# A first token mixer that multiplies unnormed columns: the root mean square enters where values, low-rank input, queries and keys are read

## The chip, the cores and the metric

The kernel runs on one core of a Trainium2 chip. The metric is device time in microseconds (us) from start to end of one execution; 0.2% of it, about 2.8 us, is what a measurement of this kernel can tell from no change. A core has a matrix engine (TensorE, PE in the views; its weight loads are PEld), a vector engine (VectorE, DVE), an engine for functions of one operand (ScalarE, ACT), a general engine (GpSimd, POOL) and SyncE (SP), which issues most transfers. Matmuls write to eight banks of 512 float32 columns; everything else lives in on-chip memory of 128 partitions. The engines run side by side, each through its own list in order, and wait for each other on semaphores.

## The reference

A decoder trunk of two layers on 256 tokens of 1024 channels, float32. Each layer norms x, mixes tokens, adds, norms again, mixes channels (dense SwiGLU in the first layer, top-2-of-8 experts in the second), adds. What the change touches is the beginning of the first layer:

```python
def rmsnorm(x, g):
    y = x * lax.rsqrt(jnp.mean(x * x, axis=-1, keepdims=True) + EPS)
    return y * g

def token_mixer(hn, w_in, w_a2, b_a, ...):          # hn = rmsnorm(x, ln1_g[l])
    p = hn @ w_in                                   # 1024 x 6672
    xc, gb_c, gc_c, q, k, v, g_out, a_low, gate_a, gate_b = split(p)
    log_a = log_sigmoid(a_low @ w_a2 + b_a) / 16    # gates of the linear attention
    b = cumsum(log_a) within chunks of 64 tokens    # exp(b) weighs q and k
    ...
```

The root mean square is one number for a token. A product of `x * g` with any columns of `w_in` is therefore the wanted product, but for a factor of each token that can be multiplied in later.

## The kernel before

Every float32 product is made of three matmuls of rounded parts: an operand is split into a high part (ScalarE copies it with rounding: `w_hi`, `xt_hi`) and a low part (VectorE subtracts: `w_lo`, `xt_lo`), and hi·hi, hi·lo and lo·hi are summed in a bank. Weights come by SP's queue in chunks of 1 MiB into a ring of six raw slots; each chunk is two *pieces* of 1024 columns per partition. `split` (L541 on ScalarE, L815 on VectorE) makes a piece's parts; `until(q)` does so for all pieces up to q, `after(chunk)` up to six pieces past a chunk. Where `until` and `after` stand in an engine's code thus fixes the order in which weight pieces and other work alternate there; nothing reorders them later.

The first mixer of `trunk` begins like this. SP's queue loads x (two halves of 512 KB) and the four parts of the value weights, then the chunks of the further units: q, k, xc0, xc1, and so on (`WIN`). ScalarE and VectorE sum the squares of x, GpSimd takes the root (`root`), VectorE multiplies x by it and by the norm's weights (`scaled`, into `hn`), TensorE turns `hn` (`transposes`), ScalarE and VectorE split what was turned (`norm_transposed`, `turned_low`). TensorE then makes the values (`value_pass`, pieces 0 to 3), the low-rank input (`low_rank`), from it z (the two matmuls of L1735), and then unit by unit q (pieces 4, 5), k (pieces 6, 7), xc0 (pieces 8, 9) and the rest (`win`, `channels`). A unit is 48 matmuls of 256 columns. Beside q and k, VectorE and ScalarE turn z into the cumulated gates b (zz, abs, Exp, Ln, zz again, two scans), and GpSimd starts on b as soon as it is there (L1521 to L1524). GpSimd also issues its own transfers behind the two roots: the low-rank weights, small tables and the constants.

Of the kernel before, what the change touches and what calls it, by code (L numbers as in the profile page):

```python
# [15 lines left out]
F32 = mybir.dt.float32  # L16
# [8 lines left out]
P = 128  # L25
D = 1024
SEQ = 256
# [57 lines left out]
N_TURNED = 10  # L85
# [51 lines left out]
K_TRI, K_ONE, K_IOTA, K_RESET = (K_BASE + P * n for n in range(4))  # L137
K_LVL = K_RESET + SEQ
# [33 lines left out]
def trunk(nc, x_d, ln1_d, w_in_d, w_al_d, w_a2_d, small_d, gla_g_d, w_br_d, w_out_d, ln2_d, fg_d, fu_d, fd_d,  # L172
          w_r_d, eg_d, eu_d, ed_d, fin_d, const_d, out_d):
    with ExitStack() as ctx:
# [41 lines left out]
        y_out, y_back = gain[:, 0:GROUPS * QW], area[:, 4608:4608 + D].bitcast(F32)  # L216
        al_both = area[:, 4096:4096 + DEPTH * KT * 2 * RANK].rearrange("p (l k r) -> p l k r", l=DEPTH, k=KT)
# [30 lines left out]
        one_row = carve(3072 + DEPTH * KT * RANK, P)[0:1, :]  # L248
# [5 lines left out]

        sg = carve(KEPT + 2048, 512)
        hf = carve(KEPT + 2560, 2, 512)
        rt = carve(KEPT + 3584, 512)
        square_out = [carve(KEPT + 2560, 512), carve(KEPT + 3072, 512)]
        perm = carve(KEPT + 2048, TB, SLOTS)
# [34 lines left out]
        rs = sb("rs", [P, TB])  # L294
        oss = sb("oss", [P, TB, HEADS])
# [15 lines left out]
        gain_in, gain_spread = sem("gain_in"), sem("gain_spread")  # L311
# [84 lines left out]
        NORM_TURNED = [N_TURNED * (n // 2) + 6 * (n % 2) for n in range(4)]  # L396

# [8 lines left out]
        def _(sp):  # L406
# [13 lines left out]
            def load_gain(n, src):  # L420
                sp.wait_ge(hn_done, 4 * n)
                sp.dma_start(gain[:, :], src.partition_broadcast(P)).then_inc(gain_in, 16)

            sp.dma_start(gain[0:1, :], ln1_d[0:1, :]).then_inc(gain_in, 16)
            sp.dma_start(x[:, 0, :], x_d[0, 0:P, :]).then_inc(x_in[0], 16)
# [7 lines left out]
            for part, landed in ((0, first_in[0]), (1, raw_in[0]), (2, first_in[1]), (3, raw_in[1])):  # L433
                dst = raw(part // 2, part % 2 * PIECE, PIECE).rearrange("p (k n) -> p k n", k=2)
                sp.dma_start(dst, rows(w_in_d[0], 2 * part, 2, C_V, 512)).then_inc(landed, 16)
                if part == 0:
                    sp.dma_start(x[:, 1, :], x_d[0, P:2 * P, :]).then_inc(x_in[1], 16)
# [58 lines left out]
            def free_main(i, n):  # L496

                m = ITEM * i + n
                if m < WORK_SLOTS:
                    sp.wait_ge(turned, N_TURNED + 6)  # L500
# [22 lines left out]
            for n in range(2 * TB):  # L523
                t, cols = n // 2, slice(512 * (n % 2), 512 * (n % 2) + 512)
                sp.wait_ge(hn_done, 4 * 4 + n + 1)
# [5 lines left out]
        def _(act):  # L531
# [33 lines left out]
            def norm_squares(n, parts, done=0):  # L565


                for p in parts:
# [7 lines left out]
                    junk = square_out[p % 2] if n == 3 else hn[:, p // 2, cols]  # L576
# [11 lines left out]
            for l in range(DEPTH):  # L588
# [6 lines left out]
                if l == 0:  # L595
                    norm_squares(0, (0,))
                    until(1)
                    norm_squares(0, (2, 3))
                    norm_transposed(0, (0,))
                    until(2)  # L600
                    norm_transposed(0, (1,))
                    until(3)
                    norm_transposed(0, (2,))
                    until(4)
                    norm_transposed(0, (3,))
# [14 lines left out]
                def value(t, l=l):  # L620
                    src = full(l, f"v{t}")
                    nc.scalar.copy(halves(v[:, t:t + 1, :]), unturned(src[:, :])).then_inc(v_done, 1)
# [3 lines left out]
                nc.scalar.activation(la[:, :, :], la[:, :, :], ACT.Ln, bias=1.0).then_inc(log_done, 1)  # L626
                after(0)
# [5 lines left out]
                after(2)  # L633
                src = full(l, "q")
                nc.scalar.mul(halves(qT[:, :, :]), unturned(src[:, :], HP), DK ** -0.5).then_inc(q_done, 1)
# [169 lines left out]
        def _(dve):  # L805
# [37 lines left out]
            def scaled(n, p):  # L843
# [3 lines left out]
                if n == 0:  # L847
                    if p < 2:
                        dve.wait_ge(gain_spread, p + 1)
# [1344 lines left out]
```

## Time and profile before

| | us |
|---|---|
| median of 3 runs (1409.5 to 1410.38) | 1409.87 |
| the profiled execution, its own time | 1410.52 |
| span from its first to its last instruction | 1408.7 |
| TensorE busy in the span | 1397.2 |
| VectorE busy | 440.0 |
| ScalarE busy | 301.4 |
| GpSimd busy | 135.1 |

The rows of the trace stand in a section of their own below. Their views: the page (sums over the span), waits (who waited for whom), the timeline (instructions in order of time; several alike in a row are one row with xcount, and its us then is from the first's start to the last's end), windows (sums over a stretch), groups by line, and transfers with the time from issue to landing. Time counts from the span's start.

### The profile page before, as it was taken

How to read it: one execution, taken by the hardware profiler on the slowest of the kernel's cores; microseconds unless marked ns; L12 is line 12 of the kernel's file. 1: busy time of each engine (PE TensorE's matmuls, PEld its weight loads, DVE VectorE, ACT ScalarE, POOL GpSimd, SP SyncE). 2: the span in 40 equal slices, each digit the busy share in tenths (PEclk: the TensorE clock that was granted, in tenths of full speed). 3: DMA queues.
4: the chain of work that ended last, by engine and by line, in shares of the span. 5: the costliest groups of instructions: out<-in, count | busy, mean ns of one | idle time of the engine just before them, and what ended most of it. 6: DMA issues, size and time to landing. Idle time of an engine off the chain costs nothing.

```text
span 1408.7 us, 34725 instructions
## 1 busy us (share of the span) xinstructions
PE 1397.2 (99%) x16039; PEld 873.6 (62%) x16039; DVE 440.0 (31%) x724; ACT 301.4 (21%) x425; POOL 135.1 (10%) x167
## 2 busy tenths in 40 slices
PE   9999999999999999999999999999999999999997
PEld 7999999999999983353353354354344344344344
DVE  6775775555777563110110110110110110110121
ACT  6554454444646430000000000000000000000000
POOL 2650000000363000000000000000000000000000
PEclk9999999999999999999999999999999999999999
DMA  9755556665565448999999999999999999999995
GB/s 326 255 180 180 180 182 207 196 207 186 174 203 200 175 176 341 417 419 419 417 418 419 417 419 414 410 420 414 413 419 411 408 422 407 409 421 413 421 419 203
DMA packets 132014, 462.73 MB, mean 328 GB/s; under 512 B 8531, under 2 KB 66545, under 8 KB 117538
## 3 DMA queue, kind: packets, MB, share of 16 engines
q1 hardware_dynamic: 126290, 449.87, 82.0%
q0 software_dynamic: 2448, 7.94, 1.5%
q8 instruction: 124, 2.03, 0.6%
q10 hardware_dynamic: 3136, 2.75, 0.6%
q14 instruction: 16, 0.13, 0.0%
HBM read 455.68 MB, written 4.86 MB: 327 GB/s over the span
## 4 chain that ended last, share of the span: by engine, by line
PE 97%; DVE 1%; issue 0%; DMA 0%; ACT 0%; POOL 0%; SPq 0%; POOLq 0%; DVEq 0%
PE banks L1602 95%; PE banks L1765 1%; DMA x<-in_x_dram 0%; DVE w_lo L819 0%; PE banks L1637 0%; DVE mem L855 0%; DVE mem L1115 0%; DVE mem L1078 0%; PE banks L1861 0%; PE banks L1735 0%; DVE xt_lo L862 0%; POOL ors L1555 0%; PE banks L1798 0%; ACT mem L577 0%; ACT xt_hi L585 0%
## 5 line engine op out<-in xcount | busy, mean ns | idle before, releaser
L1602 PE MATMUL banks<-mem 128*32 128x448 f32 (+2 forms) x11712 | 880.6, 462 | 0.2
L1602 PEld LDWEIGHTS banks<-mem 128*32 128x32 f32 (+1 forms) x11712 | 383.9, 110 | 494.4 <-issue 376.6
L819 DVE TENSOR_TENSOR w_lo<-mem,w_hi 128x1024 fp32r<-128x1024 f32 x178 | 224.3, 1279 | 112.3 <-ACT w_hi L553 111.2
L1438 DVE TENSOR_TENSOR mem<-mem,banks 128x448 f32<-128x448 f32 x48 | 26.9, 617 | 716.4 <-PE banks L1602 716.4
L1602 PE MATMUL banks<-xt_hi,w_hi 128*128 128x256 f32 x832 | 230.5, 277 | 0.0
L1602 PE MATMUL banks<-xt_hi,w_lo 128*128 128x256 f32 x832 | 229.2, 275 | 0.0
L1602 PE MATMUL banks<-xt_lo,w_hi 128*128 128x256 f32 x832 | 229.2, 275 | 0.0
L553 ACT CAST w_hi<-mem 128x1024 fp32r<-128x1024 f32 x178 | 184.3, 1048 | 159.1 <-PE banks L1602 157.4
L1602 PEld LDWEIGHTS banks<-xt_hi,w_hi 128*128 128x128 f32 x832 | 159.9, 192 | 1.1 <-issue 0.3
L1602 PEld LDWEIGHTS banks<-xt_lo,w_hi 128*128 128x128 f32 x832 | 159.9, 192 | 0.3
L1602 PEld LDWEIGHTS banks<-xt_hi,w_lo 128*128 128x128 f32 x832 | 160.0, 192 | 0.0
L767 ACT ACTIVATE mem<-banks 128x448 f32<-128x448 f32 x48 | 22.6, 544 | 403.8 <-PE banks L1602 403.8
L774 ACT COPY gain<-banks 128x512 f32<-128x512 f32 x7 | 4.1, 585 | 370.2 <-PE banks L1602 370.2
L1577 POOL DMA_INDIRECT mem<-hn_rows,mem x21 | 20.0, 951 | 647.2 <-DVE mem L1351 631.4
L1602 PE MATMUL banks<-w_hi,xt_hi 128*128 128x512 f32 (+1 forms) x160 | 59.1, 369 | 1.0 <-DVE xt_lo L1121 0.4
L1602 PE MATMUL banks<-w_lo,xt_hi 128*128 128x512 f32 (+1 forms) x160 | 57.6, 360 | 0.0
L1602 PE MATMUL banks<-w_hi,xt_lo 128*128 128x512 f32 (+1 forms) x160 | 57.6, 360 | 0.0
L1602 PE MATMUL banks<-w_hi,area 128*128 128x512 f32 x176 | 54.4, 380 | 0.0
L1602 PE MATMUL banks<-area,w_hi 128*128 128x256 f32 x256 | 43.5, 277 | 0.0
L1602 PEld LDWEIGHTS banks<-area,w_hi 128*128 128x128 f32 x256 | 38.8, 192 | 0.3 <-issue 0.3
L1493 POOL TENSOR_TENSOR rs<-ms,minus_half 128x1 f32<-128x1 f32 x10 | 6.4, 638 | 322.3 <-DVE ms L840 322.3
L1602 PEld LDWEIGHTS banks<-w_hi,area 128*128 128x128 f32 x176 | 34.8, 198 | 3.0
(228 smaller groups left out, 704.3 us busy)
## 6 DMA issues: line engine op xcount, KB each, us to landing
mem<-in_eg_dram SPq DMA_DIRECT2D x128, 896.0 KB, 13.1
mem<-in_eu_dram SPq DMA_DIRECT2D x128, 896.0 KB, 12.7
mem<-in_ed_dram SPq DMA_DIRECT2D x112, 1024.0 KB, 15.1
mem<-in_w_in_dram SPq DMA_DIRECT2D x38, 1024.0 KB, 5.4
mem<-in_fg_dram SPq DMA_DIRECT2D x11, 1024.0 KB, 5.4
mem<-in_fu_dram SPq DMA_DIRECT2D x11, 1024.0 KB, 5.3
mem<-in_fd_dram SPq DMA_DIRECT2D x11, 1024.0 KB, 4.9
mem<-in_w_br_dram SPq DMA_DIRECT2D x8, 1024.0 KB, 5.4
```

Of the source, the lines that this page charges most:

```text
L553: nc.scalar.copy(w_hi[:, q % H, :], src).then_inc(hi_done, 1)
L767: nc.scalar.activation(by_row(msg[:, g, :]), by_pair(bank[g]), ACT.Silu).then_inc(esg_done, 1)
L774: nc.scalar.copy(y_out[:, 0:512], bank[6][:, :])
L819: nc.vector.tensor_tensor(w_lo[:, q % H, :], src, w_hi[:, q % H, :].bitcast(F32), ALU.subtract).then_inc(lo_done, 1)
L1438: nc.vector.tensor_tensor(h, h, by_pair(bank[3 + g]), ALU.mult).then_inc(ehf_done, 1)
L1493: nc.gpsimd.tensor_tensor(rs[:, t:t + 1], ms[:, t:t + 1], minus_half[:, 0:1], ALU.pow).then_inc(rs_done, 1)
L1577: nc.gpsimd.indirect_dma_start(fetched[:, g * QW:(g + 1) * QW], None, hn_rows[:, :], bass.IndirectOffsetOnAxis(ap=row_i[:, g:g + 1], axis= ...
L1602: return nc.tensor.matmul(out, lhs, rhs, start=first, stop=last, skip_group_check=True)
L1765: ins = nc.tensor.matmul(bank[4 + a][(c % 2) * L:(c % 2 + 1) * L, at:at + width], lhs, rhs, start=True, stop=True)
```

## The change

The host hands the kernel a second copy of x with channels along the partitions, with the first norm's weights in front (`xt`). ScalarE and VectorE make the two parts of x times the weights straight from it (`weighed_high`, `weighed_low`, into `area`), and TensorE multiplies those with the value weights, the low-rank weights, q's and k's. No transposes, no `hn`, no spreading of the norm's weights in the first mixer. x itself is loaded after the value weights, for the sums of squares and the residual. The roots of the 256 tokens are spread over all partitions by two matmuls and copied to `rs_row`; values are multiplied by `rs` on ScalarE when they are read, the low-rank input, q and k by `rs_row` on VectorE. From xc0 on units use the normed columns: `normed` multiplies the columns by weights and `rs_row` (VectorE), `normed_high` rounds them (ScalarE), `normed_low` subtracts (VectorE).

The core of the diff:

```diff
+            columns(0, 0, KT + 2 * SEQ)
+            value_rows(0, 1, first_in[0])
+            value_rows(1, 1, second_in)
+            columns(1, KT + 2 * SEQ, KT + 4 * SEQ)
+            value_rows(2, 2, raw_in[0])
+            columns(2, KT + 4 * SEQ, KT + 8 * SEQ)
+            value_rows(4, 2, first_in[1])
+            value_rows(6, 2, raw_in[1])
+            for t in range(TB):
+                sp.dma_start(x[:, t, :], x_d[0, t * P:(t + 1) * P, :]).then_inc(x_in[t], 16)
...
@@ ScalarE
-                    norm_squares(0, (0,))
-                    until(1)
-                    norm_squares(0, (2, 3))
-                    norm_transposed(0, (0,))
...
+                        for kk in (2 * m, 2 * m + 1):
+                            ins = nc.scalar.mul(x0_hi[:, kk, :], x_cols[:, kk, :], g_cols[:, kk:kk + 1])
...
+                    weighed_high(2)
+                    weighed_high(3)
                     until(4)
                     act.wait_ge(al_in, 16)
                     nc.scalar.copy(al_both[:, :, :, 0:RANK], al_raw).then_inc(al_hi, 1)
+                    norm_squares(0, (0, 2))
+                    until(H + 1)
+                    normed_high(0)
                     until(H + 2)
...
                 nc.scalar.activation(la[:, :, :], la[:, :, :], ACT.Ln, bias=1.0).then_inc(log_done, 1)
+                if l == 0:
+                    normed_high(1)
@@ VectorE
                     until(4)
+                    own_half(0)
...
+                    own_half(1)
                     until(H)
+                    dve.wait_ge(rs_full, 1)
+                    nc.vector.tensor_copy(rs_row[:, :], bank[7][:, 0:SEQ]).then_inc(rs_kept, 1)
...
                 if l == 0:
+                    dve.wait_ge(rs_kept, 1)
+                    nc.vector.tensor_tensor(own_al, al_turned, rs_row[0:2 * RANK, :].rearrange("p (b a) -> p b a", b=2),
+                                            ALU.mult).then_inc(al_done, 1)
+                    normed(0)
                     until(H + 1)
...
+                if l == 0:
+                    normed(1)
                 dve.wait_ge(log_done, l + 1)
...
                 ins.then_inc(b_done, 1)
                 if l == 0:
+                    normed_low(0)
+                    rs_turned = rs_row[:, :].rearrange("p (b a) -> p b a", b=2)
+                    after(1)
+                    src = full(l, "q")
+                    for h in range(HP):
+                        ins = nc.vector.scalar_tensor_tensor(out=qT[:, h, :].rearrange("p (b a) -> p b a", b=2),
+                                                             in0=unturned(src[:, h * SEQ:(h + 1) * SEQ])[:, 0, :, :],
+                                                             scalar=DK ** -0.5, in1=rs_turned, op0=ALU.mult, op1=ALU.mult)
+                    ins.then_inc(q_done, 1)
+                    normed_low(1)
+                    after(2)
...
@@ GpSimd
-                root(2 * l)
                 if l == 0:
+                    pool.wait_ge(raw_in[0], 16)
...
-                    nc.gpsimd.dma_start(const[:, K_BASE:K_END], const_d[:, K_BASE:K_END]).then_inc(params_in, 16)
+                    nc.gpsimd.dma_start(const[:, K_RESET:K_REST], const_d[:, K_RESET:K_REST]).then_inc(reset_in, 16)
+                    root(0)
+                    nc.gpsimd.dma_start(const[:, K_REST:K_END], const_d[:, K_REST:K_END]).then_inc(params_in, 16)
@@ TensorE
+            keep_warm(11)
...
+                    first_piece()
+                    for m in (1, 2):
+                        for t in range(TB):
+                            first_value_pass(m, t)
+                    first_value_pass(3, 0)
+                    low_rank(claim(l, "alow"), l, (x0_hi, x0_lo))
+                    pe.wait_ge(ident_made, 1)
+                    for t in range(TB):
+                        pe.wait_ge(rs_done, t + 1)
+                        ins = mm(bank[7][:, t * P:(t + 1) * P], rs[:, t:t + 1].to_broadcast([P, P]), ident, True, True)
+                    ins.then_inc(rs_full, 1)
+                    first_value_pass(3, 1)
...
+                    if l == 0 and n < 4:
+                        channels(claim(l, WIN[n][0]), base + 2 * n, of=(x0_hi, x0_lo))
+                        return
+                    if l == 0 and n == 4:
+                        pe.wait_ge(xn_l, 2)
                     channels(claim(l, WIN[n][0]), base + 2 * n)
```

SP's queue, from its first transfer to the chunks of q and later units (`w_in` rows of 8x256; x is 128x1024, `xt` the copied columns). Before:

```order
L424 DMA gain<-in_ln_dram 1x1024
L425 DMA x<-in_x_dram 128x1024
L435 DMA mem<-in_w_in_dram 128x2x512
L437 DMA x<-in_x_dram 128x1024
L435 DMA mem<-in_w_in_dram 128x2x512 x3
L414 DMA mem<-in_w_in_dram 128x8x256 x4
```

Now:

```order
L444 DMA mem<-in_xt_dram 128x520
L448 DMA mem<-in_w_in_dram 128x512 x2
L444 DMA mem<-in_xt_dram 128x512
L448 DMA mem<-in_w_in_dram 128x2x512
L444 DMA mem<-in_xt_dram 128x1024
L448 DMA mem<-in_w_in_dram 128x2x512 x2
L459 DMA x<-in_x_dram 128x1024 x2
L425 DMA mem<-in_w_in_dram 128x8x256 x4
```

Ahead of q's chunk, the first of the 8x256 rows, there are now the columns and x, 1 MiB each, and as before 2 MiB of value weights.

VectorE from the low parts of q's weights (pieces 4 and 5) to those of k's second half and after (`w_lo` rows are weight pieces). Before:

```order
L819 TENSOR_TENSOR w_lo<-mem,w_hi 128x1024 [waits hi_done] x2
L965 COPY mem<-banks 32x256 [waits al_full]
L819 TENSOR_TENSOR w_lo<-mem,w_hi 128x1024 [waits hi_done]
L974 TENSOR_SCALAR mem<-banks,small 128x256 [waits mix_in,z_full]
L974 TENSOR_SCALAR mem<-banks,small 128x256
L978 SCALAR_TENSOR_TENSOR mem<-mem 128x512 [waits z_read]
L982 SCALAR_TENSOR_TENSOR mem<-mem 128x512 [waits log_done]
L987 SCALAR_TENSOR_TENSOR mem<-const,mem 128x256 [waits params_in,dve_step]
L987 SCALAR_TENSOR_TENSOR mem<-const,mem 128x256
L992 TENSOR_TENSOR wr_gain<-wr_raw 128x64
L994 CAST tri_b<-const 128x128
L995 CAST ones_b<-const 128x128
```

Now, the same stretch, up to the scans:

```order
L866 TENSOR_TENSOR w_lo<-mem,w_hi 128x1024 [waits hi_done] x2
L1006 COPY mem<-banks 128x256 [waits rs_full]
L1039 TENSOR_TENSOR mem<-banks,mem 32x256 [waits rs_kept,al_full]
L974 SCALAR_TENSOR_TENSOR mem<-mem 128x256 x4
L866 TENSOR_TENSOR w_lo<-mem,w_hi 128x1024 [waits hi_done]
L1049 TENSOR_SCALAR mem<-banks,small 128x256 [waits mix_in,z_full]
L1049 TENSOR_SCALAR mem<-banks,small 128x256
L1053 SCALAR_TENSOR_TENSOR mem<-mem 128x512 [waits z_read]
L974 SCALAR_TENSOR_TENSOR mem<-mem 128x256 x4
L1059 SCALAR_TENSOR_TENSOR mem<-mem 128x512 [waits log_done]
L1064 SCALAR_TENSOR_TENSOR mem<-const,mem 128x256 [waits reset_in,dve_step]
L1064 SCALAR_TENSOR_TENSOR mem<-const,mem 128x256
```

The copy of `rs_row` and eight instructions of `normed` have come into the chain from the low-rank input to b. Behind the scans VectorE had the three small rows above and then eleven weight pieces in a row; now it has:

```order
L983 TENSOR_TENSOR xt_lo<-mem,xt_hi 128x1024 [waits xn_h]
L866 TENSOR_TENSOR w_lo<-mem,w_hi 128x1024 [waits hi_done] x3
L1073 SCALAR_TENSOR_TENSOR mem<-banks,mem 128x256 [waits piece_used]
L1073 SCALAR_TENSOR_TENSOR mem<-banks,mem 128x256
L983 TENSOR_TENSOR xt_lo<-mem,xt_hi 128x1024 [waits xn_h]
L866 TENSOR_TENSOR w_lo<-mem,w_hi 128x1024 [waits hi_done] x2
L1081 TENSOR_TENSOR mem<-banks,mem 128x256 [waits piece_used]
L1081 TENSOR_TENSOR mem<-banks,mem 128x256
```

The two `xt_lo` rows are `normed_low(0)` and `normed_low(1)`, with three weight pieces (7, 8, 9) and the reading of q between them.

TensorE at k's end and xc0's beginning, where the operands go over from `area` to `xt_hi` and `xt_lo`:

```order
L1701 MATMUL banks<-area,w_hi 128x256 x2
L1701 MATMUL banks<-area,w_lo 128x256
L1701 MATMUL banks<-xt_hi,w_hi 128x256 [waits lo_done,tl_done,xn_l]
L1701 MATMUL banks<-xt_lo,w_hi 128x256
L1701 MATMUL banks<-xt_hi,w_lo 128x256
```

The first matmul of xc0 now also waits for `xn_l`, which the second `normed_low` raises.

## Rows read from the trace of the kernel before

**Rows 1.** Page: busy time of each engine; shares of the chain ending last.

```profile
PE 1397.2 (99%) x16039; PEld 873.6 (62%) x16039; DVE 440.0 (31%) x724; ACT 301.4 (21%) x425; POOL 135.1 (10%) x167
...
PE 97%; DVE 1%; issue 0%; DMA 0%; ACT 0%; POOL 0%; SPq 0%; POOLq 0%; DVEq 0%
```

**Rows 2.** Waits of SP's queue: us in total, times, the longest one.

```profile
SPq L480 <- PE banks L1602: 739.1, 358, 22.1
```

**Rows 3.** Timeline of TensorE: start, us, engine, line, operation, tiles, count [idle before].

```profile
11.45 0.64 PE L1602 MATMUL banks<-w_lo,xt_hi 128*128 128x512 f32 x1
11.88 0.63 PE L1602 MATMUL banks<-w_hi,xt_lo 128*128 128x512 f32 x1
...
23.89 1.13 PE L1735 MATMUL banks<-mem,wa 32*128 32x256 f32 x4
...
25.27 0.38 PE L1602 MATMUL banks<-w_lo,xt_hi 128*128 128x512 f32 x1
...
25.48 0.38 PE L1602 MATMUL banks<-w_hi,xt_lo 128*128 128x512 f32 x1
...
26.35 0.27 PE L1602 MATMUL banks<-xt_hi,w_hi 128*128 128x256 f32 x1
...
37.06 0.28 PE L1602 MATMUL banks<-xt_hi,w_hi 128*128 128x256 f32 x1
```

**Rows 4.** Timeline of SP's queue: the first issue.

```profile
0.72 0.35 SPq L424 DMA_DIRECT2D gain<-in_ln_dram  x1
```

**Rows 5.** Transfers issued from 4.1 to 4.5 us: count, KB each, us to landing.

```profile
mem<-in_w_in_dram SPq DMA_DIRECT2D x1, 1024.0 KB, 11.7
```

**Rows 6.** Group of L435, the value weights: issue times, us from issue to landing.

```profile
L435 SPq DMA_DIRECT2D mem<-in_w_in_dram x4: 422/453/615, 1.5 to 3.6; - x4
...
DMA to landing us min/median/max: 4.8/7.5/8.6
```

**Rows 7.** Windows: stretch, its us, busy time of each engine, PEclk, DMA share, GB/s.

```profile
8.00:12.00 4.00, 3.66 (x12) 2.67 (x11) 3.12 (x6) 3.72 (x8) 2.03 (x4) 1.00 1.04 387
22.00:34.00 12.00, 12.00 (x92) 11.01 (x90) 8.37 (x14) 8.57 (x12) 2.62 (x4) 1.00 1.10 349
```

**Rows 8.** Transfers by line: GpSimd's constants, count, KB, us to landing.

```profile
const<-in_const_dram POOLq DMA_DIRECT2D x1, 588.0 KB, 7.1
```

**Rows 9.** Timeline of ScalarE, 20 to 28 us.

```profile
21.31 2.01 ACT L553 CAST w_hi<-mem 128x1024 fp32r<-128x1024 f32 x2 [0.17 <-DMA mem<-in_w_in_dram]
26.69 0.63 ACT L625 ACTIVATE mem<-mem 128x512 f32<-128x512 f32 x1 [3.37 <-DVE mem L978]
```

**Rows 10.** Timeline of VectorE, 20 to 43 us.

```profile
20.23 2.36 DVE L819 TENSOR_TENSOR w_lo<-mem,w_hi 128x1024 fp32r<-128x1024 f32 x2 [0.23 <-ACT w_hi L553]
22.70 0.41 DVE L965 COPY mem<-banks 32x256 f32<-32x256 f32 x1
23.04 1.20 DVE L819 TENSOR_TENSOR w_lo<-mem,w_hi 128x1024 fp32r<-128x1024 f32 x1
25.05 0.88 DVE L974 TENSOR_SCALAR mem<-banks,small 128x256 f32<-128x256 f32 x2 [0.81 <-PE banks L1735]
25.96 0.69 DVE L978 SCALAR_TENSOR_TENSOR mem<-mem 128x512 f32<-128x512 f32 x1
29.30 0.69 DVE L982 SCALAR_TENSOR_TENSOR mem<-mem 128x512 f32<-128x512 f32 x1 [2.64 <-ACT mem L626]
30.02 1.27 DVE L987 TENSOR_TENSOR_SCAN mem<-const,mem 128x256 f32<-128x256 f32 x2
...
31.81 10.95 DVE L819 TENSOR_TENSOR w_lo<-mem,w_hi 128x1024 fp32r<-128x1024 f32 x8
```

**Rows 11.** Groups of VectorE by line: ns min/median/max, first and last start.

```profile
L1003 DVE TENSOR_TENSOR mem<-banks,mem x4: 678/682/684, 55.6 to 405.4; 128x512 f32<-128x512 f32 x4
...
L1011 DVE SCALAR_TENSOR_TENSOR mem<-mem,small x16: 616/736/948, 64.1 to 413.3; 128x256 f32<-128x256 f32 x16
...
L1045 DVE TENSOR_TENSOR area<-mem,area x2: 1219/1220/1220, 82.3 to 426.6; 128x1024 fp32r<-128x1024 f32 x2
```

More of the change, by code:

```diff
@@ L136 @@
 K_BASE = P
-K_TRI, K_ONE, K_IOTA, K_RESET = (K_BASE + P * n for n in range(4))
-K_LVL = K_RESET + SEQ
+K_RESET = K_BASE
+K_REST = K_RESET + SEQ
+K_TRI, K_ONE, K_IOTA = (K_REST + P * n for n in range(3))
+K_LVL = K_IOTA + P
 K_REV = K_LVL + (NL + 1) * L
@@ L294, in trunk @@
         rs = sb("rs", [P, TB])
+        rs_row = carve(5600, SEQ)
         oss = sb("oss", [P, TB, HEADS])
@@ L431, in unit_rows, with columns, value_rows @@
                 return rows(w_in_d[l], 0, KT, col, 256)
[L433 to L437, printed above, removed]
+            def columns(n, first, end):
+                sp.dma_start(g_xt[:, first:end], xt_d[:, first:end]).then_inc(xt_in[n], 16)
+            def value_rows(k0, nk, landed):
+                dst = raw(k0 // 4, k0 % 4 * 512, 512 * nk).rearrange("p (k n) -> p k n", k=nk)
+                sp.dma_start(dst, rows(w_in_d[0], k0, nk, C_V, 512)).then_inc(landed, 16)
+            columns(0, 0, KT + 2 * SEQ)
[8 more added lines that the diff above has]
+                sp.dma_start(x[:, t, :], x_d[0, t * P:(t + 1) * P, :]).then_inc(x_in[t], 16)
             for l in range(DEPTH):
@@ new lines, in normed, with normed_low @@
+                    def normed(half):
+                        for kk in range(4 * half, 4 * half + 4):
+                            ins = nc.vector.scalar_tensor_tensor(out=x_cols[:, kk, :], in0=x_cols[:, kk, :],
+                                                                 scalar=g_cols[:, kk:kk + 1], in1=rs_row[:, :],
+                                                                 op0=ALU.mult, op1=ALU.mult)
+                        ins.then_inc(xn_made, 1)
+                    def normed_low(half):
+                        kk = 4 * half
+                        dve.wait_ge(xn_h, half + 1)
+                        nc.vector.tensor_tensor(xt_lo[:, kk:kk + 4, :], x_cols[:, kk:kk + 4, :],
+                                                xt_hi[:, kk:kk + 4, :].bitcast(F32), ALU.subtract).then_inc(xn_l, 1)
@@ L1639, in transposes, with channels @@
                 ins.then_inc(turned, 1)
-            def channels(out, q0, blocks=2, counts=(None, None), ready=None):
+            def channels(out, q0, blocks=2, counts=(None, None), ready=None, of=(xt_hi, xt_lo)):
                 for half in range(2):
@@ L1678, in value_pass @@
             def value_pass(q0, m, t, ready):
[L1680 removed]
+                pe.wait_ge(tl_done, ready + 2 * t + m // 2 + 1)
                 ins = token_products(bank[4 + t][:, :], t, piece(q0 + m), m, m == 0, m == 3)
@@ L1683, in value_pass, with first_value_pass, first_piece, low_rank @@
                     ins.then_inc(piece_used, 1)
-            def low_rank(out, l):
+            def first_value_pass(m, t):
+                pe.wait_ge(tl_done, m + 1)
+                ins = token_products(bank[4 + t][:, :], t, piece(m), m, False, m == 3, (x0_hi, x0_lo))
+                if t == TB - 1:
+                    ins.then_inc(piece_used, 1)
+            def first_piece():
+                pe.wait_ge(tl_done, 1)
+                w = w_hi[:, 0, :], w_lo[:, 0, :]
+                for k, landed in ((0, first_lo), (1, lo_done)):
+                    pe.wait_ge(landed, 1)
+                    for t in range(TB):
+                        ins = token_products(bank[4 + t][:, :], t, w, 0, k == 0, False, (x0_hi, x0_lo), (k,))
+                ins.then_inc(piece_used, 1)
+            def low_rank(out, l, of=(xt_hi, xt_lo)):
                 pe.wait_ge(al_lo, 1)
```

195 lines of the change are left out of this document (105 added, 90 removed).

## The prediction

> **What bounds the kernel now.** First the page: TensorE is busy for 99% of the span and makes 97% of the chain that ended last [rows 1]. Then SP's queue: its longest waits, 739.1 us in total, are for TensorE to free slots of the expert weights [rows 2], so transfers don't set the later stages. A microsecond won or lost at the beginning is therefore one of the end, unless a later stage waits for something that doesn't move with it; I found none (the next chains off TensorE, at the read-out of the attention and at the expert routing, begin with TensorE's own results). What counts is when TensorE reaches a place behind which both kernels run alike. That is xc0's first matmul: from there on operands, order and waits are the old ones. In the timeline before, q begins at 26.35 and, 96 matmuls later, xc0 at 37.06, with no wait between [rows 3]. The profiled execution took 1410.52 us against a median of 1409.87; I take the change of that instant as the change of both and report on the median.
>
> **What is taken away.** Transposes, the scaling into `hn` and the spreading of the norm's weights go. By their absence TensorE can begin with the values when the first columns and the first value rows are in and split; 0.25 MiB of each instead of 0.5 MiB of x and a norm. That is some 5 us earlier than before, where the values' second matmul started at 11.45 [rows 3]. TensorE's own work up to q is then: 48 matmuls of 512 columns at 0.215 (25.27 to 25.48 [rows 3]) = 10.3; the low-rank input, 16 of 256 columns at half of that, 1.7; the roots' two matmuls 0.3; z 1.1 (23.89 to about 25 [rows 3]). With a start near 5.5 and short waits for value weights (the last of them landed at 3.6 + 8.6 = 12.2 before [rows 6], and as many bytes stand ahead of it now) TensorE would be done with the values near 19.6. If nothing else were late, q would begin at 20.6, 5.75 earlier. I don't expect that, because of two things that are moved.
>
> **q's weights land later.** x is loaded behind the value weights and the columns come on top: 4 MiB stand ahead of q's chunk instead of 3, all on one queue. Before, q's chunk landed at 4.2 + 11.7 = 15.9 [rows 5]; nobody missed it, as VectorE came to its two pieces at 20.23 [rows 10]. Now its landing, L, counts. Lower bound: value weights in by 12.2 - 0.4 (one issue of 0.35 less ahead [rows 4]) = 11.8, then 1 MiB of x at 387 GB/s (2.7) and 1 MiB of q at 349 (3.0) [rows 7]: 17.5, if GpSimd's transfers cost nothing. Upper bound: k's chunk of before, which had the same 5 MiB through the queue: ScalarE waited for it until 21.31 [rows 9], less 0.4: 20.9. Between them: of GpSimd's 0.98 MB (all its tables, by their shapes) only 0.34 MB are now issued early (the constants, 588 KB [rows 8], are cut, and 460 KB of them go behind the roots with two small tables); 0.64 MB less at 349 GB/s is 1.8, so 19.1 from above; the 0.34 MB added from below give 18.45. I take L = 18.5, nearer to the lower one since the early packets of the columns are no smaller than those of the value weights.
>
> **VectorE's chain from L to xc0.** `until(H)`, the parts of pieces 4 and 5, stands ahead of the copy of `rs_row` in VectorE's list; behind the copy are queued the low-rank input, and so z. Thus the roots, spread by about 18, wait until q's weights are split, and TensorE waits for z. ScalarE's two parts 2.0 [rows 9], VectorE's second 1.2 [rows 10], handing over 0.1: VectorE comes to the copy at L + 3.3. From there, in its order, by [rows 10] unless said:
> - copy and low-rank input: the old copy of 256 columns took 0.41, twice, and a hand-over: 0.9;
> - `normed(0)`, four of 128x256: no such row undisturbed. The 512-wide relative at 25.96 took 0.69, half of which is 0.35; the pair of 256-wide at 25.05 gives 0.44 each; beside GpSimd the same kind took 0.74 [rows 11]. I take 0.44, since GpSimd rests then: 1.75 (1.4 to 3.0);
> - piece 6: 1.2 (k's chunk, about 5 behind L for GpSimd's second batch, is split on ScalarE just in time);
> - zz 0.9, then abs, Exp and Ln until 29.30: 3.35, with `normed(1)` inside ScalarE's 2.65 at no cost (ScalarE's own `normed_high(0)` is over by then; Exp began at 26.69 [rows 9]); zz again 0.7; scans 1.3;
> - `normed_low(0)`, 1024 wide: 1.2 [rows 11];
> - pieces 7, 8, 9: eight such took 10.95, so 1.37 each: 4.1;
> - q read from its bank, two of 256: 0.9, as the pair at 25.05 (1.5 if GpSimd slowed them as in L1011 [rows 11]);
> - `normed_low(1)`: as a weight piece beside GpSimd, 1.4.
>
> Sum 17.7, and xc0 may begin at L + 3.3 + 17.7 = **L + 21.0**, at 39.5 with L = 18.5. Against 37.06 that is 2.45 later. TensorE's work hides in it: z at L + 4.2, q from L + 5.3 (23.8, 2.5 earlier than before), first half of k until 31.85; then it waits for piece 7 until L + 16 = 34.5, ends k at 37.2 and waits again for `normed_low(1)`. So the gain at the front is spent in three gaps of 2 to 3 us. Of the other new waits, GpSimd's for a value chunk holds back its transfers until about 8 us, still ahead of the second root behind which they stood; ScalarE loses the reading of q and k and gains two `normed_high` of 1.0 each, ahead of what VectorE takes from them. After xc0, VectorE has at 1.37 a piece half of TensorE's 2.7 and catches up; k is read before gc1 needs its bank.
>
> VectorE's eight pieces beside GpSimd at 1.37, against 1.20 alone [rows 10], and the read of a bank with one operand in on-chip memory at 678 to 684 ns whether GpSimd ran or not [rows 11] show who is slowed. The Trainium skill says the same as a rule that speaks against this change (SBUF — State Buffer, Who interferes with whom): a VectorE instruction with two inputs in SBUF contends with a GpSimd one that reads it, one with at most one such input doesn't. By the rule q's reads are undisturbed, as I took them; without it the sum would be 0.6 higher. Both `normed_low` have two such inputs, the second beside GpSimd.
>
> **The rivals.**
> - *The gain arrives.* TensorE, not VectorE, sets xc0: xc0 at 20.6 + 10.7 = 31.3, 5.75 earlier, **1404.1**. It would need L near 11 and no late piece; against it stand the bytes. Partway to it: L = 17.5 and every VectorE piece at 1.2 gives 37.8, still not earlier than before. Below that I only have reason for doubt in my reading of the lists.
> - *Slower: x and the columns push q's chunk further.* Place: SP's queue ahead of q. If GpSimd's transfers save nothing, L = 20.9, xc0 at 41.9, 4.85 later: **1414.7**. It decides from L = 18.9 on, where the loss passes 2.8. For it: k's chunk took 5.4 behind q's (15.9 to 21.31 [rows 5, 9]) with GpSimd's loads beside. Against: those are largely moved away.
> - *Slower: the clock.* Early in the kernel before, matmuls of 512 columns stood 0.43 apart (11.45 to 11.88), later 0.215 [rows 3], the engine's levels of 1.2 and 2.4 GHz, though the granted clock of the windows is 1.00 [rows 7]. If the engine falls to the lower level in the gaps, z, q and k's half are hidden by VectorE's chain, but xc0's first half of 24 matmuls (2.7) may take twice that: up to 2.7 more, 5.15 later, **1415.0**. The Trainium skill (TensorE: Matmul & The Clock Gate, Part 1: The HAM clock gate) has the slow level as the default and activity as what releases it; by that rule idle gaps cost twice. No row of before has such a gap behind a warm stretch, so the trace is silent on it.
> - *It does not do what it says* would mean z not waiting for q's pieces; the order rows rule it out.
>
> **How the numbers follow.** Forecast: 1409.87 + 2.45 = 1412.3, chance 0.55, its own range L from 17.5 to 19.1, 1411.3 to 1412.9. Queue rival 0.20, clock rival 0.12, gain rival with its way there 0.13. 0.2% is 2.8 us, about what a measurement here can tell from no change. Slower by more: the queue rival, 0.10 of the clock's, 0.12 of the forecast's upper end: 0.42. Faster by more: 0.08, the full gain. Within: 0.50. The range leaves out the full gain and the ends of the slower rivals: from 1408.5 to 1415.2.
>
> **What would show it.** Right: xc0's first matmul (`xt_hi`, 256 columns) between 38.5 and 40.1, q's first near 24, VectorE's `rs_row` copy starting within 0.2 of the end of piece 5, TensorE idle before z, inside k and before xc0, the last put down to `normed_low`. Wrong: values that end after 21 (then the front, not q's chunk, is late), a copy of `rs_row` that waits for TensorE, or xc0 without a wait before it. The queue rival shows as ScalarE waiting for q's transfer past 18.9, the clock rival as xc0 matmuls more than 0.2 apart.

## The result and the profile after

The changed kernel takes 1412.79 us (median of 13 runs, 1412.65 to 1413.58) against 1409.86 us for the kernel before (13 runs beside it): a ratio of 1.0021, 95% interval 1.0014 to 1.0028, so 2.9 us slower. The forecast was 1412.3, 2.45 us slower. The profiled execution of after has a span of 1411.1 us, against 1408.7. The traces thus show 2.4 of the 2.9: by its own time before's traced execution (1410.52) lies 0.66 above the median of its kernel, after's (1412.99) 0.20.

The page of after, to set beside [rows 1] (busy time of each engine; shares of the chain that ended last):

```profile
PE 1395.4 (99%) x16026; PEld 877.4 (62%) x16026; DVE 445.0 (32%) x741; ACT 303.6 (22%) x428; POOL 136.8 (10%) x168
...
PE 95%; DVE 3%; DMA 1%; issue 1%; ACT 0%; SPq 0%; POOL 0%; POOLq 0%; DVEq 0%; ACTq 0%
```

In the shares of the chain VectorE has gained 2% and TensorE lost 2% (they are rounded). The pieces of the chain (start, us, what) show where. Before, it ran on TensorE, but for short waits, from the first value matmul on:

```profile
10.87 2.33 PE banks L1602 x6
...
25.02 54.73 PE banks L1602 x438
```

Now it is q's chunk from its issue to its landing, ScalarE and VectorE, and TensorE from xc0 on:

```profile
5.91 13.25 DMA mem<-in_w_in_dram
...
20.25 2.36 DVE w_lo L866 x2
...
39.34 42.79 PE banks L1701 x336
```

TensorE's timeline of after, to set beside [rows 3] (columns as there; lines of code are those of the changed kernel):

```profile
7.10 0.45 PE L1701 MATMUL banks<-w_hi,area 128*128 128x512 f32 x1 [1.00 <-DVE w_lo L988]
...
17.61 1.91 PE L1701 MATMUL banks<-area 128*32 128x256 f32 x16
19.36 0.61 PE L1701 MATMUL banks<-const,rs 128*128 128x128 f32 x4
...
23.52 1.89 PE L1843 MATMUL banks<-mem,wa 32*128 32x256 f32 x4 [2.25 <-DVE mem L1039]
25.34 0.80 PE L1701 MATMUL banks<-area,w_hi 128*128 128x256 f32 x2
25.93 0.42 PE L1701 MATMUL banks<-area,w_lo 128*128 128x256 f32 x1
...
38.53 0.28 PE L1701 MATMUL banks<-area,w_lo 128*128 128x256 f32 x1
39.34 0.38 PE L1701 MATMUL banks<-xt_hi,w_hi 128*128 128x256 f32 x1 [0.54 <-DVE xt_lo L983]
```

xc0's first matmul, the last row, starts at 39.34 in place of 37.06: 2.28 later, of the span's 2.4. The values start at 7.10 instead of 10.87 (the chain above), 3.8 us earlier than before; the roots' spreading (19.36) is ready early; then TensorE stands for 2.25 us before z, since the low-rank input (L1039) is late.

VectorE's timeline of the same stretch, to set beside [rows 10]:

```profile
20.25 2.36 DVE L866 TENSOR_TENSOR w_lo<-mem,w_hi 128x1024 fp32r<-128x1024 f32 x2 [2.92 <-ACT w_hi L575]
22.53 0.42 DVE L1006 COPY mem<-banks 128x256 f32<-128x256 f32 x1
23.05 0.41 DVE L1039 TENSOR_TENSOR mem<-banks,mem 32x256 f32<-32x256 f32 x1
23.40 1.65 DVE L974 SCALAR_TENSOR_TENSOR mem<-mem 128x256 f32<-128x256 f32 x4
24.98 1.21 DVE L866 TENSOR_TENSOR w_lo<-mem,w_hi 128x1024 fp32r<-128x1024 f32 x1
...
30.34 0.69 DVE L1059 SCALAR_TENSOR_TENSOR mem<-mem 128x512 f32<-128x512 f32 x1 [1.06 <-ACT mem L670]
31.07 1.27 DVE L1064 TENSOR_TENSOR_SCAN mem<-const,mem 128x256 f32<-128x256 f32 x2
32.26 1.20 DVE L983 TENSOR_TENSOR xt_lo<-mem,xt_hi 128x1024 fp32r<-128x1024 f32 x1
33.38 4.11 DVE L866 TENSOR_TENSOR w_lo<-mem,w_hi 128x1024 fp32r<-128x1024 f32 x3
37.41 0.74 DVE L1073 SCALAR_TENSOR_TENSOR mem<-banks,mem 128x256 f32<-128x256 f32 x2
38.08 1.21 DVE L983 TENSOR_TENSOR xt_lo<-mem,xt_hi 128x1024 fp32r<-128x1024 f32 x1
```

From 20.25 to 39.29 VectorE is never idle but for hand-overs of 0.1 us or less and 1.06 us, in which it waits for the logarithm. Its first wait, 2.92 us, is for ScalarE (L575), and ScalarE's is for the transfer of q's chunk:

```profile
19.18 1.99 ACT L575 CAST w_hi<-mem 128x1024 fp32r<-128x1024 f32 x2 [2.58 <-DMA mem<-in_w_in_dram]
```

Transfer, ScalarE's parts, VectorE's list, xc0: that is the forecast's chain. The windows, to set beside [rows 7], show something that the forecast had only in a rival (stretch, its us, busy time by engine, PEclk, DMA share, GB/s):

```profile
2.00:4.00 2.00, 2.00 (x6) 1.59 (x5) 0.00 (x0) 0.01 (x1) 0.00 (x0) 1.00 0.97 203
8.00:12.00 4.00, 3.17 (x15) 2.48 (x15) 3.12 (x7) 3.43 (x6) 2.94 (x5) 1.00 1.04 406
22.00:34.00 12.00, 10.48 (x59) 9.65 (x60) 10.77 (x20) 9.28 (x11) 1.57 (x2) 0.72 1.09 354
```

Behind the gap TensorE's granted clock is 0.72 in 22 to 34 us, where before it was 1.00. z takes 1.89 us against 1.13, and q's matmuls of 256 columns stand 0.213 us apart until about 30.4, 0.111 from there: the lower level of the clock and then the upper one. So q and k need 13.3 us (25.34 to 38.53, where their last matmul starts, and its 0.11) instead of 10.7. Whether that slow q is what made the kernel slower was the question for the experiments.

### The profile page after: what moved, and what is told of

Its sections match the earlier page's. It is cut to its first block, busy times and chain, and to the rows that moved or that the text cites. A ratio compares the mean times of both kernels' runs of the same rounds, so it can differ in the third digit from the quotient of the medians.

```text
span 1411.1 us, 34724 instructions
## 1 busy us (share of the span) xinstructions
PE 1395.4 (99%) x16026; PEld 877.4 (62%) x16026; DVE 445.0 (32%) x741; ACT 303.6 (22%) x428; POOL 136.8 (10%) x168
## 4 chain that ended last, share of the span: by engine, by line
PE 95%; DVE 3%; DMA 1%; issue 1%; ACT 0%; SPq 0%; POOL 0%; POOLq 0%; DVEq 0%; ACTq 0%
PE banks L1701 93%; DVE w_lo L866 1%; DMA mem<-in_w_in_dram 1%; PE banks L1878 1%; PE banks L1736 0%; DVE mem L896 0%; DVE mem L1210 0%; SPq L448 0%; DVE mem L1173 0%; DVE xt_lo L983 0%; PE banks L1974 0%; POOL ors L1654 0%; PE banks L1911 0%; DVE mem L974 0%; DVE mem L1203 0%
## 5 line engine op out<-in xcount | busy, mean ns | idle before, releaser
L1701 PE MATMUL banks<-xt_hi,w_hi 128*128 128x256 f32 x800 | 221.4, 277 | 0.5 <-DVE xt_lo L983 0.5
L1701 PE MATMUL banks<-xt_lo,w_hi 128*128 128x256 f32 x800 | 220.0, 275 | 0.0
L1701 PE MATMUL banks<-xt_hi,w_lo 128*128 128x256 f32 x800 | 220.0, 275 | 0.0
L575 ACT CAST w_hi<-mem 128x1024 fp32r<-128x1024 f32 x177 | 183.2, 1048 | 163.3 <-PE banks L1701 158.6
L1701 PEld LDWEIGHTS banks<-xt_hi,w_hi 128*128 128x128 f32 x800 | 153.5, 192 | 1.9 <-DVE xt_lo L983 0.7
L1701 PEld LDWEIGHTS banks<-xt_lo,w_hi 128*128 128x128 f32 x800 | 153.5, 192 | 0.3
L1701 PE MATMUL banks<-w_hi,area 128*128 128x512 f32 x208 | 64.8, 381 | 1.9 <-DVE w_lo L988 1.0
L1701 PE MATMUL banks<-area,w_hi 128*128 128x256 f32 x320 | 56.8, 284 | 0.0
L1701 PE MATMUL banks<-w_hi,xt_hi 128*128 128x512 f32 (+1 forms) x144 | 52.1, 362 | 0.5 <-DVE xt_lo L1216 0.4
L1701 PEld LDWEIGHTS banks<-area,w_hi 128*128 128x128 f32 x320 | 50.6, 199 | 1.0 <-issue 1.0
L1701 PE MATMUL banks<-area,w_lo 128*128 128x256 f32 x160 | 45.1, 282 | 0.0
```

The source lines that it names most:

```text
L575: nc.scalar.copy(w_hi[:, q % H, :], src).then_inc(hi_done, 1)
L1701: return nc.tensor.matmul(out, lhs, rhs, start=first, stop=last, skip_group_check=True)
```

## The experiments

The theory: xc0's instant is set by VectorE's list alone, which starts when q's weights land; TensorE's slow q runs hidden beside it. The rival: the clock that fell in the gap costs the time. Changes below are to the changed kernel and in us against its 1412.79; times are medians of 6 to 11 runs, and the kernel before, run beside each set, gave 1409.81 to 1409.91. `H` counts pieces, `until(H)` is VectorE's splitting of q's two, and `keep_warm(n)` is n matmuls of 512 columns of zeros whose result nothing reads (idle matmuls).

Two things help in reading single traces. From xc0's first matmul to the end of the span it took 1371.6 to 1372.5 us in all eleven traced executions (1371.6 before, 1371.8 after), so what an edit does to xc0's instant is nearly what it does to the span. And ScalarE's start on q's chunk, which no edit but e4's moves, lay between 18.69 and 19.30 us; a shift of xc0 by some tenths can come from that alone.

### Idle matmuls in the gap (e3)

```
                     first_value_pass(3, 1)
+                    keep_warm(10, bank[3])
```

> Ten idle matmuls into a free bank stand in TensorE's gap before z; nothing else moves. Theory of VectorE's list: z takes 1.1 to 1.2 us instead of 1.89 and q's matmuls of 256 columns stand 0.11 us apart, so that q and the first half of k come about 2.6 us earlier; what is won is then waited for, first for piece 7 of the weights in the middle of k (ready at about 34.7) and then for normed_low(1) before xc0, which stays at 39.3 +- 0.3; the time is the same, 0 +- 0.3 us. Rival, the clock: the time falls by 2 us or more because q and k end earlier.

Measured: 1412.89 us, +0.1. TensorE:

```profile
20.70 2.35 PE L1701 MATMUL banks<-zeros 128*128 128x512 f32 x10
23.04 1.13 PE L1844 MATMUL banks<-mem,wa 32*128 32x256 f32 x4
...
34.36 0.49 PE L1701 MATMUL banks<-area,w_hi 128*128 128x256 f32 x2 [1.96 <-DVE w_lo L866]
...
38.85 0.38 PE L1701 MATMUL banks<-xt_hi,w_hi 128*128 128x256 f32 x1 [1.54 <-DVE xt_lo L983]
```

z is back at 1.13 and q at the upper level, and what that wins is spent in two waits for VectorE: for piece 7 in the middle of k, and for `normed_low(1)`. xc0 stands 0.49 earlier than in after because q's weights were split 0.48 earlier in this execution (19.77 against 20.25), not because of the clock. (At 545 us this trace is still 0.48 ahead of after's, at its end 0.1: the long expert stage took that much longer in it.) The clock rival falls for this kernel: the slow q is free of charge. These are also the gaps that the forecast had drawn; in after the lower clock filled the one in k.

### One more step on VectorE's list (e6)

```
+                    for kk in range(4):
+                        nc.vector.scalar_tensor_tensor(out=(qT, kT)[kk // 2][:, kk % 2, :], in0=x_cols[:, kk, :], scalar=g_cols[:, kk:kk + 1],
+                                                       in1=rs_row[:, :], op0=ALU.mult, op1=ALU.mult)
                     normed(0)
```

> VectorE makes the first half of the normed columns twice (four further operations of the same shape, whose output nothing reads), 1.65 us by the changed kernel's row. Theory of VectorE's list: everything behind it on VectorE moves by that, xc0's first matmul to 40.9 to 41.0 us, the time 1.6 us longer than the changed kernel's, about 1414.4 us. Rival, TensorE's clock and its own work decide when xc0 starts (k's end at 38.55): half of it is hidden, at most 0.8 us longer. Rival, the gap before xc0 grows from 0.8 to 2.4 us and the clock falls in it, so that xc0 runs at the lower level as z and q did: 1.6 us and 2 to 3 us more, 1416.5 us or later.

Measured: 1414.42 us, +1.63. VectorE's added step and xc0:

```profile
23.28 1.65 DVE L1042 SCALAR_TENSOR_TENSOR mem<-mem 128x256 f32<-128x256 f32 x4
```

```profile
40.80 0.38 PE L1704 MATMUL banks<-xt_hi,w_hi 128*128 128x256 f32 x1 [1.54 <-DVE xt_lo L983]
```

A step of 1.65 us on VectorE costs 1.63 us of the time, though TensorE is busy for 99% of after's span. (xc0 stands 1.46 later than in after, short of the 40.9 expected, as q's weights were split 0.12 earlier in this execution, 20.13 against 20.25.) xc0's matmuls stay at the upper level behind the gap of 1.54 us.

### q's weights earlier (e4)

```
-            for t in range(TB):
-                sp.dma_start(x[:, t, :], x_d[0, t * P:(t + 1) * P, :]).then_inc(x_in[t], 16)
...
                     load(c + n, unit_rows(l, n))
+                    if l == 0 and n == 5:
+                        for t in range(TB):
+                            sp.dma_start(x[:, t, :], x_d[0, t * P:(t + 1) * P, :]).then_inc(x_in[t], 16)
```

> The rows of x (1 MB) are read after the sixth chunk of weights instead of ahead of the first; the squares are taken from the transposed x in place of x, so the roots that the rest works with are not those of x's rows, and only the time is meant. Theory of the queue and VectorE's list: q's first chunk lands 2.7 us earlier, at about 16.4 instead of 19.15 us, the list hangs on it and xc0's first matmul comes as much earlier as the row of roots allows (its last matmul ran at 19.4 us, behind values): with the squares no longer waiting for x the roots may come earlier too. Between 1.0 us (if the roots' matmuls at 19.4 take over as what the list starts with: copy at 19.6 in place of 22.53, less 2 us for the rounding of piece 4 and 5 that still stands ahead) and 2.9 us earlier; taken: 2.7 us, xc0 at about 36.6, the time 2.7 us shorter and so about that of the kernel before. Rival, the clock or TensorE's own work decides: under 1 us.

Measured: 1410.68 us, -2.1; against the kernel before 1.0006 (0.9997 to 1.0016). ScalarE, VectorE and TensorE:

```profile
16.26 2.01 ACT L576 CAST w_hi<-mem 128x1024 fp32r<-128x1024 f32 x2 [0.18 <-DMA mem<-in_w_in_dram]
```

```profile
19.82 0.42 DVE L1006 COPY mem<-banks 128x256 f32<-128x256 f32 x1
```

```profile
36.63 0.38 PE L1704 MATMUL banks<-xt_hi,w_hi 128*128 128x256 f32 x1 [1.54 <-DVE xt_lo L983]
```

The edits that take the squares from the transposed x and let VectorE wait for x later are left out above. ScalarE starts on q's chunk 2.9 us earlier than in after (16.26 against 19.18), the copy of the roots' row starts 2.71 earlier (0.2 of the 2.9 goes into its wait for the roots' spreading, which ends at 19.18 + 0.61) and xc0 2.71 earlier (36.63 against 39.34), at the expected 36.6. The profiled span is 2.7 shorter, the median 2.1; the 0.6 between them is where the two traced executions lie among their kernels' runs (e4's 1410.22 is 0.46 under its median, after's 0.20 over). So x in the queue ahead of q carries most of the loss, 2.1 of 2.9; 0.9 is left by the medians, though xc0 stands 0.43 earlier in this trace than in that of the kernel before, and no trace places it.

### The roots ahead of q's pieces (e1), and with idle matmuls in k (e8)

```
-                    until(H)
                     dve.wait_ge(rs_full, 1)
                     nc.vector.tensor_copy(rs_row[:, :], bank[7][:, 0:SEQ]).then_inc(rs_kept, 1)
...
+                    until(H)
                     normed(0)
```

> VectorE reads the row of reciprocal roots and turns the low-rank input before it waits for q's weights and rounds them (in the changed kernel the row is read at 22.53 us though its last matmul ran at 19.4). Theory of VectorE's list: the same list follows, with only the waiting for q's chunk left free at its head, so xc0's first matmul comes 0.3 to 0.5 us earlier than 39.34, at about 38.9, and the time falls by 0.4 us. TensorE's gap of 2.25 us before z goes (z at about 21.2, 1.13 us long as in the kernel before), q starts at about 22.2 instead of 25.3 and its matmuls of 256 columns stand 0.11 us apart; k then stops for piece 7, which VectorE still delivers at about 34.2, so that a gap of about 3 us stands in the middle of k. Rival, the clock: if it is the slow z and q (the granted clock of 0.72 in 22 to 34 us) that carry the loss, then xc0 comes 2 us or more earlier and the time falls by 2 us or more.

Measured: 1413.24 us, +0.45, where -0.4 was expected. VectorE's list comes earlier, as was expected of it: its row of pieces 7 to 9 starts at 32.77 (after: 33.38) and `normed_low(1)` ends at 38.68. But 0.40 of that is q's chunk, on which ScalarE started at 18.78 in this execution; the reordering itself won 0.2, half of what was expected. And TensorE:

```profile
20.84 1.13 PE L1843 MATMUL banks<-mem,wa 32*128 32x256 f32 x4
...
34.24 0.80 PE L1701 MATMUL banks<-area,w_hi 128*128 128x256 f32 x2 [4.04 <-DVE w_lo L866]
34.83 0.42 PE L1701 MATMUL banks<-area,w_lo 128*128 128x256 f32 x1
...
39.53 0.39 PE L1701 MATMUL banks<-xt_hi,w_hi 128*128 128x256 f32 x1
```

z and q come early, so the waiting moves into k, as one gap of 4.04 us behind which the clock falls. k's second half runs at the lower level, 5.3 us instead of 2.7, and xc0 starts without a wait for VectorE, 0.85 after `normed_low(1)`. Here the clock does decide. (e1's ten runs spread over 2.1 us, 1412.24 to 1414.36, so its +0.45 by the medians is weak evidence; the trace, of a run of 1413.37, shows the cause.) To see whether that is all, sixteen idle matmuls were put into that gap:

```
                 for half in range(2):
+                    if half and of[0] is x0_hi and q0 == MIX_BASE[0] + 6:
+                        keep_warm(16, bank[3])
```

> The row of roots first, as in the run where xc0 came no earlier, and sixteen idle matmuls (3.8 us) in TensorE's gap between k's halves. Theory, that there the clock fell in the gap of 4.04 us and k's second half took 5.3 instead of 2.7 us and so covered what VectorE had won: now the second half runs from 34.2 to 36.9 at the full rate, xc0 comes with normed_low(1) at 38.7 to 38.9, and the time is 0.7 to 0.9 us shorter than that run's 1413.24, 1412.3 to 1412.5 us. Rival, something else held xc0 there: again 39.5 us and 1413.2 us.

Measured: 1412.57 us, 0.67 less than e1. TensorE:

```profile
34.40 0.49 PE L1701 MATMUL banks<-area,w_hi 128*128 128x256 f32 x2 [0.54 <-DVE w_lo L866]
...
38.89 0.38 PE L1701 MATMUL banks<-xt_hi,w_hi 128*128 128x256 f32 x1 [1.55 <-DVE xt_lo L983]
```

xc0 waits for VectorE again, at 38.89. So the clock's fall was what held xc0 in e1, and what is left is the list: 0.22 less than after, the 0.2 that the reordering wins. (The time is a little above the 1412.3 to 1412.5 expected, by less than the runs' own spread.)

### The low half early (e2), and with idle matmuls before z (e7)

```
                     rs_turned = rs_row[:, :].rearrange("p (b a) -> p b a", b=2)
+                    until(H + 2)
+                    normed_low(1)
                     after(1)
...
-                    normed_low(1)
                     after(2)
```

> VectorE rounds piece 7 and makes the low half of the second half of the normed columns ahead of pieces 8 and 9 and of q's reading; nothing else moves. Theory of VectorE's list: normed_low(1), which ended at 39.29 us, ends 3.4 us earlier, at about 35.9, and then k's end on TensorE (38.55 us, behind q at the lower clock) decides: xc0 at about 38.6, the time 0.7 us shorter than the changed kernel's; the gap of 0.8 us before xc0 is gone. Rival, that VectorE's list alone decides and q's clock does not matter: xc0 at 36 to 36.5 and the time 2.4 us or more shorter, as before. Rival, that xc0 waits for its own weights or for a bank that q's reading frees: nothing changes, 0 +- 0.3 us.

Measured: 1411.15 us, -1.64. TensorE:

```profile
23.42 1.13 PE L1844 MATMUL banks<-mem,wa 32*128 32x256 f32 x4 [1.73 <-DVE mem L1039]
24.47 0.55 PE L1702 MATMUL banks<-area,w_hi 128*128 128x256 f32 x2
24.82 0.42 PE L1702 MATMUL banks<-area,w_lo 128*128 128x256 f32 x1
...
34.75 0.49 PE L1702 MATMUL banks<-area,w_hi 128*128 128x256 f32 x2 [0.34 <-DVE w_lo L866]
...
37.53 0.35 PE L1702 MATMUL banks<-xt_hi,w_hi 128*128 128x256 f32 x1
```

As expected xc0 no longer waits for VectorE but for k's end. That end came 1 us earlier than I had it, since in this execution z still ran at the upper level and the clock fell later and for less long (from 24.47 to about 28.1): k's second half had to wait for piece 7 (0.34). With the gap before z filled as in e3:

> Both at once: piece 7 and normed_low(1) ahead of pieces 8 and 9 and of q's reading, and ten idle matmuls in the gap before z. With the low halves early, xc0 started at k's end (37.53 us), and k's second half had waited 0.34 us for piece 7, so the clock in q was nearly covered there too. Theory: k's second half starts with piece 7 at 34.6 us, xc0 at 37.2 to 37.3; the time 0.2 to 0.3 us shorter than that with the low half early alone (1411.15), about 1410.9 us. Rival, the clock in q costs what it takes (1.9 us there): 1409.3 us.

Measured: 1411.05 us, 0.1 less than e2. k's second half waits 1.57 us for piece 7 and starts at 34.68, xc0 at 37.47: piece 7 is the bound of both, and the clock in q costs nothing here either.

### VectorE's list in the order in which TensorE needs it (e5, e9)

```
-                    until(H)
                     dve.wait_ge(rs_full, 1)
...
-                    normed(0)
-                    until(H + 1)
+                    until(H)
...
                 if l == 0:
+                    normed(0)
+                    until(H + 1)
                     normed(1)
+                    until(H + 2)
+                    normed_low(0)
+                    normed_low(1)
+                    until(H + 4)
                 dve.wait_ge(log_done, l + 1)
```

with the two old `normed_low` taken out and ScalarE's `normed_high(0)` put behind the logarithm.

> VectorE's list in another order, all of its work kept: the row of roots and the low-rank input first, then q's two pieces, the additions of z and the absolute value, both halves of the normed columns with k's pieces 6 and 7 between them, both low halves, pieces 8 and 9, and only then the scans and the readings of q and k. ScalarE takes the logarithm before it rounds the normed columns. Theory of VectorE's list: z at 20.8 and q at 21.9 us as in the run with the roots first; piece 6 is ready at about 27.2 us when q ends at 27.2, piece 7 at 30.0 when k's first half ends, so TensorE runs on without a long gap and its clock stays up; k ends at about 32.9, xc0 starts with piece 8 at about 33.9 in place of 39.34: 5.4 us earlier, the time at 1407.4 us, 2.4 us under the kernel before. Rival, that what was put behind xc0 (scans, GpSimd's exponents behind them, the readings of q and k) is late for what waits for it: a part or all of the 5.4 us comes back later as a wait of TensorE behind 45 us, and the time is 1409 us or more. Rival, that a gap before k drops the clock as in the run with the roots first: xc0 at 36 to 37 us and the time at about 1410 us.

Measured: 1407.96 us, -4.8; against the kernel before 0.9986 (0.9977 to 0.9995). Between 16 us and xc0 TensorE has no gap but the one right before xc0:

```profile
33.92 0.35 PE L1702 MATMUL banks<-xt_hi,w_hi 128*128 128x256 f32 x1 [0.48 <-DVE w_lo L865]
...
39.99 0.35 PE L1702 MATMUL banks<-xt_hi,w_hi 128*128 128x256 f32 x1 [0.47 <-DVE w_lo L865]
```

xc0 stands at 33.92, 5.42 earlier, and the granted clock in 22 to 34 us is 1.00. A second wait of 0.47, before xc1, gives a part back: the time falls by 4.8, 0.6 less than the 5.4 expected. Both waits are for a piece of weights, so a last run made them finer: xc0's halves wait for one half of the normed columns each, piece 8 goes between the two low halves, and ScalarE splits pieces 10 and 11 before it waits for the scans.

> The reordered kernel with two waits made finer: xc0's first half waits for the first half of the normed columns alone (VectorE makes piece 8 between the two low halves), and ScalarE rounds pieces 10 and 11 before it waits for the scans. Theory: the gaps of 0.48 us before xc0 (33.92) and 0.47 us before xc1 (39.99) go, xc0 at 33.4 and xc1 at 38.9 to 39.0 us, the time 1.0 us shorter than the reordered kernel's 1407.96, at about 1407.0 us. Rival: what is late behind 45 us (GpSimd's exponents, which hang on the scans) takes over: no change, 1408 us.

Measured: 1407.20 us; against the kernel before 0.9981 (0.9972 to 0.9990), 2.7 us faster than it and 5.6 faster than the changed kernel. The interval leaves out 1, but 2.7 us is no more than the 2.8 that were named at the start as the least to tell from no change. xc0 starts without a wait, at 33.65 in an execution whose list began 0.38 later (20.58 against 20.20); the wait before xc1 is still there:

```profile
39.74 0.35 PE L1705 MATMUL banks<-xt_hi,w_hi 128*128 128x256 f32 x1 [0.53 <-DVE w_lo L867]
```

So about three quarters of the expected 1.0 us came by the medians (the traced execution, 1407.95, is the slowest of the eleven).

## Why the prediction was right

Its mechanism held, and the experiments show it: what VectorE's list or its start (L) loses or wins is for the most part found in the time (1.63 of 1.65 in e6, 2.1 of 2.7 in e4), and the gain at the front goes into waits. That the number came so close, xc0 at 39.34 against 39.5, is luck: L came 0.65 too late and the list 0.9 too short, and the two errors nearly cancel. Its steps, as the prediction put them:

- **L**, q's landing: 18.5 forecast, 19.16 measured (5.91 + 13.25), inside the bounds and just past its own range's 19.1. The term was too small by 0.65. About 0.45 of that stood already at the value weights, forecast at 11.8: the last of them was issued at 4.16 and landed 8.1 later, at 12.3, so that the issue saved at the front won nothing. x landed at 15.87 (ScalarE's wait below), and x, q and GpSimd's early bytes took 6.9 together instead of 6.7. Group of the value weights, and ScalarE at x's second half:

```profile
L448 SPq DMA_DIRECT2D mem<-in_w_in_dram x5: 421/434/557, 1.2 to 4.2; - x5
...
DMA to landing us min/median/max: 4.0/5.7/8.1
```

```profile
15.87 0.63 ACT L599 ACTIVATE mem<-x 128x512 f32<-128x512 f32 x1 [0.26 <-DMA x<-in_x_dram]
```

- **The queue rival** gave its own sign, ScalarE waiting for q's transfer past 18.9, and the sign came: 19.18. It is the same chain as the forecast's with a later L, and what was measured is its mild end, far from its 20.9. With a list as long as forecast, this L would have put xc0 at 40.2 and the time at about 1413.
- **L + 3.3** to the copy: 3.4. Right.
- **The list from the copy to xc0**, 17.7: measured 16.8 (22.53 to 39.34). Too large by 0.9: q's reading took 0.74, not 0.9, the second `normed_low` 1.21, not 1.4, `normed` 1.65, not 1.75, and the hand-overs less.
- **The start of the values**, near 5.5: 7.10. The first columns landed at 4.53, where ScalarE begins on them, and the parts of columns and weights on ScalarE and VectorE took the 2.6 from there. The values ended at 21.1 instead of 19.6. By the prediction's own list, values that end after 21 were a sign of being wrong. Here the sign misleads: the roots were spread by about 20.0 (19.36 + 0.61), the copy waited for q's pieces and not for TensorE, and the gap before z took up the delay. (The front's sum is off by 0.1, as 19.6 and 1.1 make 20.7; nothing hangs on it.)
- **Three gaps, 2 to 3 us each**: one of 2.25 before z, none in k and 0.54 before xc0. This step failed as drawn. The forecast put q at 23.8 with matmuls at the upper level; q began at 25.34 at the lower one, and TensorE worked slowly where it would have waited.
- **The clock rival** had the event right: the clock did fall in the first gap, and in z and q the fall was hidden by VectorE's list, as the prediction had said of them. The part that it priced, up to 2.7 us in xc0, did not come: xc0's matmuls stand 0.111 apart. When a fall does cost, e1 shows: behind the gap of 4.04 us in k, the slow second half of k ended after VectorE's list. The falls behind gaps (0.72 in 22 to 34 us) agree with what the Trainium skill says (TensorE: Matmul & The Clock Gate, Part 1: The HAM clock gate), that activity is what releases the throttle. What a fall costs only the chain of waits told.
- **q's reading beside GpSimd** was taken as undisturbed, and nothing slowed it: 0.74 for two, less than the 0.9 taken. GpSimd, which took 1.39 for a product beside a weight piece, took 0.40 for one beside q's reading:

```profile
36.37 1.39 POOL L1621 TENSOR_TENSOR mem<-mem 128x128 f32<-128x128 f32 x1
37.72 0.40 POOL L1620 TENSOR_TENSOR mem<-mem 128x128 f32<-128x128 f32 x1
```

  The Trainium skill's rule (SBUF — State Buffer, Who interferes with whom), that a VectorE instruction with two inputs in SBUF contends with a GpSimd one that reads it, and one with at most one such input, outside its 2-port modes, doesn't, agrees with these rows. Pieces 7 to 9, with two such inputs, took 1.37 each; the second `normed_low`, priced like them, took 1.21 beside GpSimd.

The ratio lies just past the edge between "within 0.2%" (chance 0.50) and "slower by more" (0.42), as 2.9 us is 0.21%; the forecast's 2.45 was 0.17%.

## What to carry to other kernels

An earlier start of the bounding engine is worth nothing if the helper that feeds it works through an in-order list that does not come earlier too: here the same change cost 2.9 us with VectorE's list as first written and won 2.7 us with the lists in the order in which TensorE needs their results. Before filling a gap of TensorE to keep its clock, look at what ends the next wait: a slow stretch in front of a later wait cost nothing here (e3), and in e1 only the part of it that stuck out past VectorE's list, about 0.8 of 2.6 us. A transfer that had slack may become the head of the chain when something is queued ahead of it.

## What the hardware showed unexpectedly

The clock fell behind short gaps, but not by their length alone: TensorE was at the lower level behind gaps of 1.73 (e2, from 24.47 on), 2.25 (after), 2.43 (e6) and 4.04 us (e1), and stayed at the upper one behind 1.54 (e3, e6, before xc0), 1.77 (e4, in k) and 1.96 us (e3, in k). q's slow stretch lasted 3.6 us in e2 and 5.1 in after, k's 5.3 in e1. e2 and after run the same instructions up to q, so two executions alike can differ in this. And the start of the kernel's transfers was slow, 203 GB/s in 2 to 4 us against 406 in 8 to 12; by 12 us the changed kernel had moved as much as the kernel before, 3.5 MB by the windows of both.
